# 1/rms folded into x at the split in two of four FFNs, with the silu read from PSUM

## The chip, the cores and the metric

The kernel runs on one core of one Trainium2 chip. The metric is the device time of one execution in microseconds, as the median of several runs. Its engines are TensorE (PE in the rows, its weight loads PEld), VectorE (DVE), ScalarE (ACT), GpSimd (POOL) and SyncE (SP), which issues all DMAs here. Each runs its own instruction stream in program order; they meet only at semaphores.

## What is computed

A trunk of two layers over 1024 prompt tokens and 8 decoded samples, with a model width of 1024. Layer 0 mixes tokens with gated linear attention and retention, layer 1 with an mLSTM and a gated linear recurrence (RG-LRU); behind each mixer stands a SwiGLU FFN of inner width 2816. Cut to what the change touches:

```python
def rmsnorm(x, g):
    y = x * lax.rsqrt(jnp.mean(x * x, axis=-1, keepdims=True) + EPS)
    return y * g

def swiglu(h, w_up, w_down):
    g, u = jnp.split(h @ w_up, 2, axis=-1)
    return (jax.nn.silu(g) * u) @ w_down

x = x + mix
x = x + swiglu(rmsnorm(x, norm_ffn[layer]), ffn_w_up[layer], ffn_w_down[layer])
```

All of it is fp32 in and out.

## The kernel before

**Layout.** x lies transposed in SBUF: features on partitions in 8 tiles (`KT`), tokens along the row. The tokens are cut in two blocks, A with 512 tokens and B with 512 tokens and the 8 samples (`W = (512, 520)`). A product with full precision is made of three passes: each operand is split into a rounded high part and the low remainder, and PE adds high·high, low·high and high·low (`dense`, L720; `down`, L774). So an output tile of 128 features, a *unit*, is 24 matmuls in A and, since 520 columns are cut into two pieces of 260, 48 in B.

**Weights.** They come in blocks of 128x1024 through 4 slots. SP issues the DMA (L569), ACT makes the high part `wh` (L1065), POOL the low part `wl` (L1319).

**Norm.** 1/rms depends on the token, that is on the column, and the gain g on the feature. Before the change x is split as x·g, without 1/rms, for every product: `x_split` on ACT makes the high part (`xh`, L1075) and the square (L1079), `x_split` on DVE the low part (`xl`, L1495), and POOL adds up the squares (L1329, L1331). PE adds them over the partitions with a matmul by ones (L817), and ACT turns the sum to 1/rms (`rs`, L1106 and L1108). DVE then multiplies each output unit by `rs` as it takes it out of PSUM (`by_rs`, L1482; L1484 where a scale joins it).

**FFN.** An up group is 4 units: gate 0, up 0, gate 1, up 1 (`("up", L, X, g, q)`, q from 0 to 3). For a gate unit DVE writes `sq` = PSUM · rs (L1482), ACT applies silu in place (L1181), POOL multiplies by rs once more (L1422), which is the factor that the up unit lacks; DVE multiplies the up unit's PSUM by it (`hf`, L1711). ACT and DVE split `hf` into `hidh` (L1186) and `hidl` (L1717). The 8 units of `down` follow, and DVE adds each to x (L1698). There are 11 groups (`NG`) in each of the four FFNs.

**The order of the work.** `order()` writes out one list of steps; every engine walks it and does its part of each step. `Plan` gives each unit its PSUM banks (4 in turn; a unit of A takes one, a unit of B two) and the count for which PE waits before it may write there again. The two blocks are interleaved, so that the scan of one runs under the FFN of the other. Around the change the list reads: out(0, B) with the split for norm 4; the projections of layer 1 for A; FFN(0, B), under which A's mLSTM runs; out(1, A) with the split for norm 6; the projections of layer 1 for B; FFN(1, A), under which B's mLSTM runs.

**The projections** are 1 small unit and 24 units (`IN1` gives their order; I count them i = 0 to 23). The RG-LRU runs inside them: for each of its four tiles j, the convolution `rc` on DVE (L1849 to L1862, result `xc`) stands after unit i = 2+4j; the two gate matmuls `rg` on PE (L806), taken out of PSUM by ACT (`rR`, `rI`, L1239), after i = 4+4j; the first part of the recurrence `ru` (ACT L1245 to L1248, DVE L1888 and L1890) after i = 5+4j; the second (ACT's square root L1251, DVE L1893 to L1908) after i = 6+4j, ahead of the next `rc`. The four rg of a block are rg(0) to rg(3) below.

## Time and profile before

| | us |
|---|---|
| median of 3 runs | 2537.85 |
| the three runs | 2533.5, 2537.85, 2540.03 |
| the profiled execution, whole | 2540.39 |
| its span, first to last instruction | 2538.6 |
| PE busy | 2463.8 (97%) |
| DVE, ACT, POOL busy | 997.7, 932.3, 1247.9 |
| mean granted TensorE clock | 0.987 of full speed |

The span is the time from the first to the last instruction of the profiled execution; 1.79 us lie around it. Busy time of an engine leaves out its waits. Times within the execution are counted from the start of the span.

### The profile page before, as it was taken

To read this page: it belongs to the slowest core of one execution; us is meant where nothing else is said; L and a number is where in the kernel's file an instruction comes from. 1 tells how busy PE (TensorE), PEld (TensorE's weight loads), DVE (VectorE), ACT (ScalarE), POOL (GpSimd) and SP (SyncE) were. 2 spreads that over 40 slices of the span, in tenths; PEclk is the share of its full clock that TensorE was granted. 3 is DMA by queue.
4 is the path that set the end of the run, shared out by engine and by line. 5 is a ranking of instruction groups with operands and counts; after the bars stand their busy time and mean duration, and the time that the engine had idled before them with its cause. 6 is when DMAs were issued, how large, how long until landed. Compare 5 with 4: busy or idle time off the path is not lost.

```text
span 2538.6 us, 36778 instructions
## 1 busy us (share of the span) xinstructions
PE 2463.8 (97%) x15570; PEld 2207.5 (87%) x15570; DVE 997.7 (39%) x1705; ACT 932.3 (37%) x1217; POOL 1247.9 (49%) x667
## 2 busy tenths in 40 slices
PE   8999999899999999999999898999999999999997
PEld 5889997688877887999999888988887779999997
DVE  3513245334434534443343633544433354222223
ACT  5342345243323455433333345444432234222223
POOL 2645456455544644444445563343445456544453
PEclk9999999999999999999999999999999999999998
DMA  4222232322323222222222232222232323222222
GB/s 165 92 80 75 67 129 87 115 72 70 113 83 108 86 92 85 91 76 92 91 73 95 68 106 72 79 92 81 83 127 85 106 87 115 92 92 92 92 84 84
DMA packets 73347, 233.18 MB, mean 92 GB/s; under 512 B 8768, under 2 KB 12896, under 8 KB 73184
## 3 DMA queue, kind: packets, MB, share of 16 engines
q1 hardware_dynamic: 73184, 230.82, 27.6%
q8 instruction: 124, 2.03, 0.3%
q14 instruction: 39, 0.32, 0.0%
HBM read 221.74 MB, written 9.05 MB: 91 GB/s over the span
## 4 chain that ended last, share of the span: by engine, by line
PE 68%; DVE 5%; issue 2%; ACT 2%; POOLq 2%; POOL 1%; DVEq 1%; DMA 1%; ACTq 0%; SPq 0%
PE ps L720 46%; PE ps L774 16%; POOLq L1325 1%; DMA wr<-in_wblk 1%; ACT wh L1065 1%; DVE mixl L1688 1%; PE ps L806 0%; DVE mixl L1690 0%; POOL rsB L1331 0%; POOL wl L1319 0%; PE ps L882 0%; PE ps L923 0%; PE ps L920 0%; PE ps L987 0%; DVE sq L1482 0%
## 5 line engine op out<-in xcount | busy, mean ns | idle before, releaser
L1319 POOL TENSOR_TENSOR wl<-wr,wh 128x1024 fp32r<-128x1024 f32 x393 | 942.4, 2410 | 645.0 <-ACT wh L1065 644.3
L720 PE MATMUL ps<-xh,wh 128*128 128x260 f32 (+2 forms) x3296 | 887.0, 323 | 7.8 <-ACT rR L1239 5.1
L720 PE MATMUL ps<-xh,wl 128*128 128x260 f32 (+2 forms) x3296 | 874.8, 320 | 0.0
L720 PE MATMUL ps<-xl,wh 128*128 128x260 f32 (+2 forms) x3296 | 873.6, 320 | 0.0
L720 PEld LDWEIGHTS ps<-xh,wh 128*128 128x128 f32 (+1 forms) x3296 | 546.5, 189 | 66.4 <-issue 20.1
L720 PEld LDWEIGHTS ps<-xh,wl 128*128 128x128 f32 (+1 forms) x3296 | 545.8, 188 | 45.8
L720 PEld LDWEIGHTS ps<-xl,wh 128*128 128x128 f32 (+1 forms) x3296 | 545.6, 188 | 45.5 <-issue 2.4
L1065 ACT ACTIVATE wh<-wr 128x1024 fp32r<-128x1024 f32 (+2 forms) x396 | 409.5, 1045 | 434.8 <-DMA wr<-in_wblk 431.0
L774 PE MATMUL ps<-hidh,wh 128*128 128x260 f32 (+1 forms) x1024 | 277.9, 325 | 23.1 <-ACT wh L1065 8.4
L1181 ACT ACTIVATE sq<-sq 128x512 f32<-128x512 f32 (+1 forms) x88 | 55.9, 635 | 598.6 <-DVE sq L1482 598.5
L774 PE MATMUL ps<-hidl,wh 128*128 128x260 f32 (+1 forms) x1024 | 275.1, 322 | 0.0
L774 PE MATMUL ps<-hidh,wl 128*128 128x260 f32 (+1 forms) x1024 | 274.2, 321 | 0.0
L774 PEld LDWEIGHTS ps<-hidh,wh 128*128 128x128 f32 x1024 | 170.5, 189 | 44.2 <-ACT wh L1065 11.6
L1422 POOL TENSOR_TENSOR sq<-sq,rsB 128x520 f32<-128x520 f32 x44 | 59.9, 1362 | 289.1 <-ACT sq L1181 289.1
L1422 POOL TENSOR_TENSOR sq<-sq,rsA 128x512 f32<-128x512 f32 x44 | 57.7, 1311 | 280.6 <-ACT sq L1181 280.5
L1698 DVE TENSOR_TENSOR xB<-ps,xB 128x520 f32<-128x520 f32 x184 | 128.5, 699 | 161.3 <-PE ps L774 106.4
L1698 DVE TENSOR_TENSOR xA<-ps,xA 128x512 f32<-128x512 f32 x192 | 130.5, 688 | 139.4 <-PE ps L774 89.1
L774 PEld LDWEIGHTS ps<-hidh,wl 128*128 128x128 f32 x1024 | 170.0, 188 | 15.2
L774 PEld LDWEIGHTS ps<-hidl,wh 128*128 128x128 f32 x1024 | 170.4, 189 | 13.9
L1711 DVE TENSOR_TENSOR hf<-ps,sq 128x512 f32<-128x512 f32 (+1 forms) x88 | 61.0, 694 | 280.4 <-PE ps L720 261.3
L1186 ACT ACTIVATE hidh<-hf 128x512 fp32r<-128x512 f32 (+1 forms) x88 | 55.9, 635 | 240.7 <-DVE hf L1711 240.7
L720 PE MATMUL ps<-mixh,wh 128*128 128x260 f32 (+1 forms) x384 | 103.5, 324 | 4.6 <-issue 3.7
(357 smaller groups left out, 2258.5 us busy)
## 6 DMA issues: line engine op xcount, KB each, us to landing
wr<-in_wblk SPq DMA_DIRECT2D x392, 512.0 KB, 3.7
xr<-in_xT SPq DMA_DIRECT2D x8, 260.0 KB, 5.9
xB<-in_xT SPq DMA_DIRECT2D x8, 260.0 KB, 5.8
out_yT<-xB SPq DMA_DIRECT2D x8, 260.0 KB, 2.2
xr<-in_xT SPq DMA_DIRECT2D x8, 256.0 KB, 6.3
xA<-in_xT SPq DMA_DIRECT2D x8, 256.0 KB, 5.5
Ss<-in_s_even SPq DMA_DIRECT2D x1, 2048.0 KB, 10.2
out_ss_even<-Ss SPq DMA_DIRECT2D x1, 2048.0 KB, 9.5
```

The costliest lines, as they stand in the source:

```text
L720: mm = pe.matmul(ps[0:cols, b + c, 0:n], wt[:, w], xt[:, e:e + n], start=first, stop=end)
L774: mm = pe.matmul(ps[:, b + c, 0:n], wt[:, w], xt[:, t + lo:t + lo + n], start=first, stop=end)
L1065: act.activation(wh[n % 4][:, 0:w], wr[n % 4][:, 0:w], ACT.Copy).then_inc(s_hi, 1)
L1181: act.activation(t, t, ACT.Silu).then_inc(s_si, 1)
L1186: act.activation(hidh[:, t], hf[:, t], ACT.Copy).then_inc(s_hh, 1)
L1319: pool.tensor_tensor(wl[n % 4][:, 0:w], wr[n % 4][:, 0:w], wh[n % 4][:, 0:w].bitcast(F32), ALU.subtract).then_inc(s_lo, 1)
L1325: pool.drain()
L1422: pool.tensor_tensor(t, t, rs[X][:], ALU.mult).then_inc(s_sr, 1)
L1688: v.scalar_tensor_tensor(lo, src, pcol(f"gn{L}", h), hi, ALU.mult, ALU.subtract).then_inc(s_ml, 1)
L1698: v.tensor_tensor(t, bank(pl.bank[u], X), t, ALU.add).then_inc(s_evd, 1)
L1711: v.tensor_tensor(cut(hf[:, t:t + W[X]], X), bank(pl.bank[u], X), cut(sq[q // 2][:, 0:W[X]], X), ALU.mult).then_inc(s_evd, 1)
```

## The change

`FOLDED` names two of the four FFNs, (0, B) with norm 4 and (1, A) with norm 6. For these:

- In out(0, B) and out(1, A) ACT now makes the square alone (`x_split`); DVE does nothing for them there.
- In the projections between out and the FFN, 8 steps `xf` (i = 8 to 15) and 8 steps `xg` (i = 10 to 17) are added. For `xf` DVE writes x·g·rs in fp32 (`x_scaled`, into the place of the low part), and ACT makes the high part of it (`x_scaled_hi`). For `xg` DVE makes the low part in place (`x_scaled_lo`). Within a position i they stand ahead of rc, rg and ru.
- In the FFN the gate unit is complete when PE is done: ACT applies silu from PSUM to `sq` and so frees the bank; DVE's L1482 and POOL's L1422 are gone, and the up unit is multiplied by `sq` as before. The bank counts of `Plan` follow.

The other two FFNs, (0, A) and (1, B), stay as they were. The diff, cut to its core. Of the functions in it `x_split`, `x_scaled_hi` and `hidden_gate` are ACT's, `x_scaled`, `x_scaled_lo` and `up` are DVE's:

```diff
+FOLDED = {(0, B): 4, (1, A): 6}
...
             if i == 0:
                 add(("nrm", n))
                 add(("nrv", n))
+            if 8 <= i < 16:
+                add(("xf", n, i - 8))
+            if 10 <= i < 18:
+                add(("xg", n, i - 10))
             for s in at.get(i, ()):
                 add(s)
...
-            e = "A" if k == "rg" else "D"
+            e = "A" if k == "rg" or k == "up" and x[1:3] in FOLDED and x[4] % 2 == 0 else "D"
...
-            if k in ("sm", "in", "up"):
+            if k in ("sm", "in", "up") and e == "D":
                 rs_cur[X] = count[e]
...
+        xfold = [at("xf0", [P, KT * W[A]], F32, rP + U), at("xf1", [P, KT * W[B]], F32, rSA + 2 * U)]
...
             def x_split(n, m):
                 X, g = NORMS[n]
                 src = source_ready(act, n, m)
-                if g:
-                    if n == 4:
-                        act.wait_ge(s_ss0, 16)
+                if g and n not in FOLDED.values():
...
+            def x_scaled_hi(n, m):
+                X = NORMS[n][0]
+                act.wait_ge(s_xf, KT * list(FOLDED.values()).index(n) + m + 1)
+                act.activation(tile(split_of(n)[0], m, X), tile(xfold[X], m, X), ACT.Copy).then_inc(s_xh, 1)
...
             def hidden_gate(it, X, q):    # ACT
+                t = sq[q // 2][:, 0:W[X]]
+                if it[1:3] in FOLDED:
+                    u = pl.u[it]
+                    act.wait_ge(s_unit, u + 1)
+                    if it[3]:
+                        act.wait_ge(s_evd, pl.evac["up", it[1], X, it[3] - 1, q + 1])
+                    elif it[1:3] == (1, A):
+                        act.wait_ge(s_rgo, 64)
+                    act.activation(cut(t, X), bank(pl.bank[u], X), ACT.Silu).then_inc(s_eva, 1)
+                    return
                 act.wait_ge(s_evd, pl.evac[it])
-                t = sq[q // 2][:, 0:W[X]]
                 act.activation(t, t, ACT.Silu).then_inc(s_si, 1)
...
-                elif k == "up" and v[3] % 2 == 0:
+                elif k == "up" and v[3] % 2 == 0 and (v[0], v[1]) not in FOLDED:
                     n_gates += 1
                     hidden_gate(v[1], v[3], n_gates)
...
+            def x_scaled(n, m):
+                X, g = NORMS[n]
+                if n == 4:
+                    v.wait_ge(s_ss0, 16)
+                v.scalar_tensor_tensor(tile(xfold[X], m, X), tile(x[X], m, X), pcol(g, m), rs[X][:],
+                                       ALU.mult, ALU.mult).then_inc(s_xf, 1)
+
+            def x_scaled_lo(n, m):
+                X = NORMS[n][0]
+                hi, lo = (tile(t, m, X) for t in split_of(n))
+                v.drain()
+                v.wait_ge(s_xh, KT * XI[n] + m + 1)
+                v.tensor_tensor(lo, tile(xfold[X], m, X), hi.bitcast(F32), ALU.subtract).then_inc(s_xl, 1)
...
             def up(it, L, X, g, q, n):
                 if q % 2 == 0:
-                    v.drain()
-                    if (L, X, g, q) == (1, A, 0, 0):
-                        v.wait_ge(s_rgo, 64)
+                    if (L, X) in FOLDED:
+                        return
+                    v.drain()
                     by_rs(it, sq[q // 2][:, 0:W[X]], X)
                 else:
                     u = pl.u[it]
-                    v.wait_ge(s_sr, n)
+                    if (L, X) in FOLDED:
+                        v.wait_ge(s_eva, pl.evac["up", L, X, g, q - 1])
+                    else:
+                        v.wait_ge(s_sr, n)
```

How it moves instructions shows best in the projections of layer 1 for B. ACT's instructions from the first part of the recurrence ahead of rg(2) to rg(2)'s first result, before (wh are weight blocks, rT at L1251 is the square root of the recurrence, rR the result of rg):

```order
L1248 ACTIVATE rR<-rR,cl 128x520
L1065 ACTIVATE wh_50<-wr_58 128x1024
L1251 ACT_TABLE_LOAD
L1251 ACTIVATE rT<-rT 128x520
L1065 ACTIVATE wh_51<-wr_59 128x1024
L1065 ACTIVATE wh_52<-wr_60 128x1024
L1239 ACT_TABLE_LOAD
L1239 ACTIVATE rR<-ps,par 128x520
```

The same stretch now (L1113 is `x_scaled_hi`; the other lines are the same instructions, some 20 lines further down):

```order
L1269 ACTIVATE rR<-rR,cl 128x520
L1074 ACTIVATE wh_50<-wr_58 128x1024
L1113 ACTIVATE xh_69<-xf_79 128x512
L1272 ACT_TABLE_LOAD
L1272 ACTIVATE rT<-rT 128x520
L1074 ACTIVATE wh_51<-wr_59 128x1024
L1113 ACTIVATE xh_69<-xf_79 128x512
L1074 ACTIVATE wh_52<-wr_60 128x1024
L1113 ACTIVATE xh_69<-xf_79 128x512
L1260 ACT_TABLE_LOAD
L1260 ACTIVATE rR<-ps,par 128x520
```

Three high parts of x, each waiting for DVE's `xf`, now stand in this stretch: ahead of the square root, ahead of the second weight block and ahead of rg(2)'s result.

DVE in the same place, from the first part of the recurrence to the scan of its second part, before (qk<-ps takes a projection unit out of PSUM):

```order
L1888 TENSOR_TENSOR rI<-rI,xc_231 128x520
L1890 SCALAR_TENSOR_TENSOR rT<-rE,rT 128x520
L1484 SCALAR_TENSOR_TENSOR qk_98<-ps,rsB 128x520
L1893 TENSOR_TENSOR rI<-rI,rT 128x520
L1895 SCALAR_TENSOR_TENSOR vm_99<-rR,hl__223,rI 128x512
```

And now (L1525 is `x_scaled`, L1533 `x_scaled_lo`):

```order
L1525 SCALAR_TENSOR_TENSOR xf_79<-xA,par,rsA 128x512
L1928 TENSOR_TENSOR rI<-rI,xc_233 128x520
L1930 SCALAR_TENSOR_TENSOR rT<-rE,rT 128x520
L1507 SCALAR_TENSOR_TENSOR qk_100<-ps,rsB 128x520
L1525 SCALAR_TENSOR_TENSOR xf_79<-xA,par,rsA 128x512
L1533 TENSOR_TENSOR xl_70<-xf_79,xh_69 128x512
L1933 TENSOR_TENSOR rI<-rI,rT 128x520
L1935 SCALAR_TENSOR_TENSOR vm_101<-rR,hl__225,rI 128x512
```

An `xf` and an `xl` stand between the unit taken out and the second part of the recurrence, and an `xf` ahead of its first part. After the convolution that follows, another pair stands between the next two units taken out.

In FFN(0, B) the gate's way out of PSUM leaves DVE. DVE from the end of a down group to the mLSTM's step before:

```order
L1717 TENSOR_TENSOR hidl<-hf,hidh 128x520
L1698 TENSOR_TENSOR xB<-ps,xB 128x520 x6
L1482 TENSOR_TENSOR sq_65<-ps,rsB 128x520
L1711 TENSOR_TENSOR hf<-ps,sq_65 128x520
L1806 SCALAR_TENSOR_TENSOR Cn<-Cn,WL,ps 128x129 x4
```

DVE now:

```order
L1757 TENSOR_TENSOR hidl<-hf,hidh 128x520
L1735 TENSOR_TENSOR xB<-ps,xB 128x520 x6
L1751 TENSOR_TENSOR hf<-ps,sq_65 128x520
L1846 SCALAR_TENSOR_TENSOR Cn<-Cn,WL,ps 128x129 x4
```

L1482 is gone from in front of `hf`; on ACT the silu stands where it stood and reads `ps` instead of `sq`.

## Rows read from the trace of the kernel before

**Rows 1.** The page: busy time by engine, with its share of the span.

```profile
PE 2463.8 (97%) x15570; PEld 2207.5 (87%) x15570; DVE 997.7 (39%) x1705; ACT 932.3 (37%) x1217; POOL 1247.9 (49%) x667
```

**Rows 2.** Stretches: length, busy PE, PEld, DVE, ACT, POOL; PEclk; DMA share; GB/s.

```profile
894.00:1041.00 147.00, 147.00 (x645) 117.36 (x644) 58.06 (x78) 75.55 (x84) 63.72 (x28) 1.00 0.28 90
1041.00:1424.00 383.00, 381.73 (x3178) 380.25 (x3177) 152.69 (x270) 136.68 (x186) 179.55 (x87) 1.00 0.26 86
...
1458.00:1502.00 44.00, 43.82 (x195) 36.17 (x194) 17.94 (x18) 22.47 (x31) 32.57 (x19) 1.00 0.31 100
1502.00:1671.00 169.00, 157.84 (x1241) 153.57 (x1240) 65.29 (x108) 73.23 (x81) 63.42 (x27) 0.98 0.25 82
1671.00:2057.00 386.00, 384.28 (x1779) 313.58 (x1778) 163.10 (x320) 139.08 (x187) 184.80 (x94) 0.99 0.29 96
```

**Rows 3.** PE's waits: whole span, then 1424 to 1458.

```profile
PE ps L907 <- DVEq L1771: 2.6, 2, 1.4
...
PE ps L774 <- DVE hf L1711: 2.0, 1, 2.0
```

**Rows 4.** Groups by form; the gate's three operations in block B.

```profile
L1482 DVE TENSOR_TENSOR sq<-ps,rsB 128x520 f32<-128x520 f32 x44 | 30.8, 700 | 190.3 <-PE ps L720 180.9 <-ACT rsB L1108 9.1
L1422 POOL TENSOR_TENSOR sq<-sq,rsB 128x520 f32<-128x520 f32 x44 | 59.9, 1362 | 289.1 <-ACT sq L1181 289.1
L1181 ACT ACTIVATE sq<-sq 128x520 f32<-128x520 f32 x44 | 28.1, 639 | 317.6 <-DVE sq L1482 317.6
```

**Rows 5.** Groups by form: nearest kin of the added operations.

```profile
L1968 DVE SCALAR_TENSOR_TENSOR xA<-xA,par,rsA 128x512 f32<-128x512 f32 x8 | 5.4, 739 | 0.0
L1495 DVE SCALAR_TENSOR_TENSOR xl<-xA,par,xh 128x512 fp32r<-128x512 f32 x24 | 34.7, 1453 | 6.5 <-ACT xh L1075 6.5
L1075 ACT ACTIVATE xh<-xA,par 128x512 fp32r<-128x512 f32 x24 | 17.1, 710 | 0.8 <-DVE xA L1698 0.8
```

**Rows 6.** Timeline of A's projections, DVE, ACT and PE, up to rg(2).

```profile
967.07 0.69 DVE L1484 SCALAR_TENSOR_TENSOR qk<-ps,rsA 128x512 f32<-128x512 f32 x1 [2.35 <-PE ps L720]
968.30 1.00 DVE L1893 TENSOR_TENSOR rI<-rI,rT 128x512 f32<-128x512 f32 x1 [0.55 <-ACT rT L1251]
972.33 4.37 DVE L1854 SCALAR_TENSOR_TENSOR xc<-vm,par,xc 128x511 f32<-128x511 f32 x3
...
966.35 1.28 ACT L1251 ACT_TABLE_LOAD   x1
967.64 0.63 ACT L1251 ACTIVATE rT<-rT 128x512 f32<-128x512 f32 x1
...
977.75 1.88 PE L806 MATMUL ps<-xc,wrg 128*128 128x512 f32 x4
```

**Rows 7.** Timeline of B's projections, DVE and POOL, up to rg(2).

```profile
1585.54 0.70 DVE L1484 SCALAR_TENSOR_TENSOR qk<-ps,rsB 128x520 f32<-128x520 f32 x1 [3.67 <-PE ps L720]
1586.56 1.00 DVE L1893 TENSOR_TENSOR rI<-rI,rT 128x520 f32<-128x520 f32 x1 [0.32 <-ACT rT L1251]
...
1596.11 2.39 DVE L1856 SCALAR_TENSOR_TENSOR xc<-cvt,par,xc 128x3 f32<-128x3 f32 x1
...
1599.17 0.68 DVE L1482 TENSOR_TENSOR qk<-ps,rsB 128x520 f32<-128x520 f32 x1
...
1596.13 2.35 POOL L1319 TENSOR_TENSOR wl<-wr,wh 128x1024 fp32r<-128x1024 f32 x1 [2.01 <-ACT wh L1065]
```

**Rows 8.** PE's waits in B's projections, 1502 to 1671.

```profile
PE ps L720 <- ACT rR L1239: 5.1, 2, 2.6
PE ps L806 <- DVE qk L1484: 2.4, 1, 2.4
```

**Rows 9.** A stretch at the lower clock, and two pieces of the chain, 48 matmuls each.

```profile
1572.50:1575.80 3.30, 3.30 (x17) 3.30 (x16) 0.00 (x0) 3.22 (x5) 3.30 (x2) 0.50 0.02 5
...
1385.57 5.77 PE ps L720 x48
1572.22 7.53 PE ps L720 x48
```

More of the change, by code:

```diff
@@ L488, in build @@
             "whi", "wlo", "unit", "evd", "eva", "xh", "xl", "sq", "acc", "nrm", "nq"))
-        (s_lod, s_sq0, s_acc0, s_sqe, s_acce, s_nrme, s_rse) = (sem(n) for n in (
-            "wlod", "sq0", "acc0", "sqe", "acce", "nrme", "rse"))
+        (s_xf, s_lod, s_sq0, s_acc0, s_sqe, s_acce, s_nrme, s_rse) = (sem(n) for n in (
+            "xf", "wlod", "sq0", "acc0", "sqe", "acce", "nrme", "rse"))
         (s_si, s_sr, s_hh, s_hl, s_ga, s_mh, s_ml, s_fin) = (sem(n) for n in (
@@ L1268, in _ @@
                     x_first_square(v[0])
+                elif k == "xf":
+                    x_scaled_hi(*v)
                 elif k == "xe":
@@ L1488, in x_split @@
                 X, g = NORMS[n]
-                if not g:
+                if not g or n in FOLDED.values():
                     return
@@ L1993, in _ @@
                     x_first_square(z[0])
+                elif k == "xf":
+                    x_scaled(*z)
+                elif k == "xg":
+                    x_scaled_lo(*z)
                 elif k == "dh":
@@ L2029, in _ @@
                 elif k == "up":
-                    n_gates += z[3] % 2
+                    n_gates += z[3] % 2 and (z[0], z[1]) not in FOLDED
                     up(it, *z, n_gates)
```

## The prediction

> **What bounds the kernel.** I read the page first: PE is busy for 97% of the span, the other engines for half of it or less [rows 1]. So work saved on DVE, ACT or POOL shows in the time only where PE waits for it, and work added there costs only where it makes PE wait. The busy time by stretch says where that is. In the body of FFN(0, B) PE is busy for 381.73 of 383 us, in that of FFN(1, A) for 384.28 of 386; in out(1, A) for 43.82 of 44; in the projections of A for all 147 us. Only the projections of B leave it idle, for 11.2 of 169 us [rows 2]. So the change takes work from stretches where PE does not wait, and adds work to a stretch where it does. Next come the waits, to see what the few idle us are made of, then the timelines of the two projections, since the price there is one of order and not of load.
>
> **What it removes.** In each of the two FFNs 22 gate units lose DVE's multiplication (0.70 us) and POOL's (1.36 us) [rows 4]: 44 x 0.70 = 31 us of DVE, 44 x 1.36 = 60 us of POOL. Nearly all of it is worth nothing. The bound in the body is PE, with 1.3 and 1.7 us of idle time in all. If that cover were gone, the chain from gate unit to `hf` would be 0.70 + 1.36 = 2.1 us shorter each time. What it is worth stands at two places. At the head of each FFN the mLSTM's rows on DVE hold up PE, 2.6 us in two waits; after it PE waits 2.0 us for `hf` where FFN(0, B) ends [rows 3]. At the head one L1482 leaves the queue in front of these rows, and a POOL operation that stands beside them: between 0 and all of 2.6; I take 1.4, two times 0.70. At the two ends the silu comes 0.7 us earlier and POOL's weight block starts up to 1.36 us earlier: between 0 and 4, I take 1.6. Together **-3.0**.
>
> **What the silu from PSUM adds.** The bank of a gate unit is now freed by ACT. PE needs it back two units later in B. ACT waits 317.6 us for L1482 ahead of 44 silus [rows 4], 7 us each: it is ready before the unit is, so the bank comes free as early as now. In the body I cost it at **0**; what hides it is ACT's idle time. The silu is a read of PSUM, as L1482 is.
>
> **What leaves the out stages.** 16 high parts on ACT (0.71 us) and 16 low parts on DVE (1.45 us) [rows 5], 35 us in all. PE has 0.2 us of idle time in out(1, A) [rows 2], so **0**; next late there is nothing.
>
> **What the projections get.** In each: 8 `xf` and 8 `xl` on DVE, 8 `xh` on ACT, no DMA. An `xf` reads x, g and rs; its kin is the final norm, 0.74 us. But the same kind of operation, the old `xl`, took 1.45 us in the mean [rows 5]. The difference is POOL: a DVE operation on SBUF that is issued while POOL works on a weight block ends with POOL's. L1856 on 128x3 elements took 2.39 us, from 1596.11 to 1598.50, and POOL's `wl` ran from 1596.13 to 1598.48 [rows 7]. So one added operation is between 0.74 us and 0.74 + 2.35 = 3.1; I take 0.74 for those on the path and keep the other end for the range. The Trainium skill (SBUF — State Buffer, "SBUF: two separate sides") makes a rule of it that speaks against this change: DVE and POOL take a shared port pair for a whole instruction, and DVE needs it with two SBUF inputs. By it each `xf` and `xl` can be held up, while the L1482 that goes, with one input in PSUM, can't; the sum with one hold-up on each of the four paths below would be 4 x 2.35 = 9.4 us higher.
>
> *A, up to rg(2).* Now DVE takes unit i = 10 out (967.07, 0.69 us) and starts the recurrence's second part at 968.30, when ACT's square root has ended; the convolution behind it ends at 976.70 and PE comes to rg(2) at 977.75 [rows 6]. So there are 1.05 us of slack. After the change ACT has an `xh` ahead of that square root, and it waits for an `xf` that waits for the unit taken out: 967.76 + 0.74 + 0.71 (`xh`) + 1.28 (table load) + 0.63 (square root) = 971.12, against 968.30: 2.8 us late, 1.8 more than the slack. Upstream, `xf` and `xh` of i = 9 stand in the same way ahead of the exponentials of the first part, and delay unit 10's way out by another 1 to 2 us. I take 3.1 us of stall for rg(2) and the same for rg(3), where the same steps stand; rg(0) and rg(1) have at most an `xf` behind their convolution. **+6.2**; the ends are 0 (the slack is larger than here) and 10.
>
> *B, up to rg(1) to rg(3).* A unit takes two banks here, so PE's rg must have the two units before it taken out. DVE works nearly without a gap from 1585.54 to 1599.85 [rows 7], 14.3 us for three units taken out, in which PE computes two. PE waits 2.4 us for it at rg(2), and 2.4 at rg(3), a second row of the same kind; and 5.1 in two waits for ACT's `rR` [rows 8]. At rg(1) an `xh` (0.71) now stands on ACT ahead of `rR`: +0.7. At rg(2) the path is: second part of the recurrence no sooner than 1586.24 + 0.74 + 0.71 + 1.28 + 0.63 = 1589.6 instead of 1586.56, +3.0; then `xf` and `xl` between the next two units taken out, +1.5. Against that, the weight block whose `wl` holds up L1856 is made later, since ACT's `xh` waits in front of it: -1.5. That leaves 3.0 for rg(2). For rg(3) it is the same, and its ACT queue gains one more `xh` ahead of `rR`: 3.7. **+7.4**; the ends are 2 and 13.
>
> *Clock.* When PE ran again after one of these waits its clock was 0.50 of full speed, 1.2 instead of 2.4 GHz, for at least 3.3 us: 48 matmuls took 7.53 us and not 5.77 [rows 9], 1.8 us more. The mean clock of 0.98 over the 169 us of B's projections [rows 2] makes two such stretches (2 x 3.3 x 0.5 / 169 = 0.02) for the waits there, so not every wait has one. One more such stretch: **+1.8**, between -1 and +5.
>
> One rule of the skill would make the paths longer. The table load took 1.28 us and the square root followed 0.01 us behind it (966.35 + 1.28 = 967.63, start 967.64) [rows 6]. The Trainium skill (ScalarE: Activation LUTs, "What ACT_TABLE_LOAD costs") adds a drain and has 2.66 us for a switch; by that the four paths would be 4 x 1.38 = 5.5 us longer. The sum goes by the row.
>
> **Sum:** -3.0 + 6.2 + 7.4 + 1.8 = +12.4 us on the profiled execution's 2540.39, that is 2552.8. This execution lies 2.5 us above the median of the runs, so against the median it is 2537.85 + 12.4 = **2550**. About 0.3% (7.6 us) is what a measurement of this kernel can tell from no change; the forecast is slower by 0.5%.
>
> **Rivals.**
> *1. The projections absorb it; not slower.* DVE is busy for only 58 of 147 us in A's projections and 65 of 169 in B's [rows 2], so 16 operations of 0.74 us, 12 us, fit in by load. If ACT's square root does not wait as I work out, and DVE has its second part done within the 1.05 us of slack at rg(2) of A, PE notices nothing; in B the evacuations would stay as late as now. It decides at the point where the delay of L1893 falls below 1.05 us; the order of ACT's instructions speaks against it. Then -3.0 and the 0.7 at rg(1) remain: 2537.85 - 2.3, some 2536.
> *2. Only one block pays.* A's slack holds, as a hold-up by POOL that now falls on the convolution (4.37 us for three operations of some 0.74 each [rows 5, 6]) moves elsewhere; only B's two waits grow: -3.0 + 7.4 = 2542. For it speaks that hold-ups move as soon as anything does; against it that the 2.8 us are counted without any.
> *3. Hold-ups between DVE and POOL multiply.* One on each of the four paths and two more stretches at the lower clock: 12.4 + 9.4 = 2560. For it speaks the mean of 1.45 us of the old `xl`; against it that ACT, held up by `xh`, hands POOL its blocks later, when DVE is past. The skill's rule on the port pair, named above, would make this the regular case.
> *4. The change does not do what it says* would be that the moved split is waited for by the FFN's first unit. It is ready at i = 17, six units ahead; I give it nothing.
>
> **How the numbers follow.** Forecast (2545 to 2557): 0.50. Rival 2 (2539 to 2545): 0.25. Rival 1 (2534 to 2538): 0.14. Rival 3 (2557 to 2564): 0.11. The range takes in the lower bound of the sum, -3 + 0 + 2 - 1 = -2, so 2536, and most of rival 3: 2536 to 2562, with about 1 in 10 below and 1 in 10 above. Slower by over 0.3% is above 2545.5: nearly all of the forecast and rival 3, 0.60. Faster by over 0.3% is below 2530.2 and would take more than all the idle time that the removed work can end: 0.04, as a tail of rival 1. Within 0.3%: 0.36.
>
> **What would show it.** In the profile after: L1482 on `sq` 44 times instead of 88 and L1422 44 instead of 88; no new wait of PE in the bodies of FFN(0, B) and FFN(1, A), which stay at PE's pace; out(1, A) as long as before. In the projections PE's waits for L806 in A, where there are none now, at rg(2) and rg(3), of 2 to 4 us each; in B waits of 5 to 6 us there instead of 2.4; L1893's kin starting 2.8 us or more after its unit is taken out instead of 0.5. Wrong would be the step on ACT's order, if A's projections still take 147 us; the step on what is hidden, if either FFN body gets shorter by more than 2 us or PE waits there for ACT's silu; and the whole, if the time falls below 2536.

## The result, and the profile after

| | us |
|---|---|
| after, median of 13 runs | 2547.07 (2544.07 to 2549.34) |
| before, median of 13 runs | 2539.9 (2533.5 to 2545.56) |
| ratio after / before, 95% interval | 1.0030 (1.0021 to 1.0038) |
| profiled execution after, whole and span | 2547.07, 2545.3 |

The change makes the kernel 7.2 us slower by the medians, 6.7 us by the two profiled executions. +12.4 was forecast, and a time of 2550 us. The page of the profile after, first part:

```profile
span 2545.3 us, 36711 instructions
PE 2468.8 (97%) x15570; PEld 2214.8 (87%) x15570; DVE 967.9 (38%) x1677; ACT 930.1 (37%) x1217; POOL 1189.0 (47%) x623
```

Against [rows 1], POOL has 59 us less to do, as the prediction counted. DVE's 30 us less are a balance: 31 us of gate operations and 25 us of low parts left, 36 us of `xf` and `xl` came, and some 10 us more went because operations that stayed were held up less. PE has as many matmuls as before but 5.0 us more of busy time: the same work at a lower clock, as the granted clock by stage shows below. The groups by form, after:

```profile
L1445 POOL TENSOR_TENSOR sq<-sq,rsB 128x520 f32<-128x520 f32 x22 | 28.8, 1309 | 153.0 <-ACT sq L1202 153.0
L1199 ACT ACTIVATE sq<-ps 128x520 f32<-128x520 f32 x22 | 13.3, 604 | 125.4 <-PE ps L729 125.3
L1533 DVE TENSOR_TENSOR xl<-xf,xh 128x520 fp32r<-128x520 f32 x8 | 11.7, 1459 | 0.7
L1525 DVE SCALAR_TENSOR_TENSOR xf<-xB,par,rsB 128x520 f32<-128x520 f32 x8 | 7.1, 890 | 0.0
```

The change does what it says: POOL's gate multiplication is down from 44 to 22 for block B [rows 4], and 22 silus read PSUM in its place. ACT waits for PE before them (125.3 us), not PE for ACT. Of the added operations the `xf` cost what their kin cost (0.75 us in the median, 0.74 [rows 5]) but for one, held up to 1.87; an `xl` took 1.45 us in the mean, and 0.70 in the median of the 16.

Where the time went. I cut both executions at the end of the last PE work of each stage, all in us. "FFN" here runs to the end of its last down group but one, and so holds the head, the body and most of the end. The last group itself is left out: in FFN(0, B) it took 16.1 us before and 16.0 after, in FFN(1, A) 11.1 and 11.0.

| stage | before | after | difference |
|---|---|---|---|
| projections of A | 144.3 | 150.9 | +6.6 |
| FFN(0, B) | 400.9 | 396.1 | -4.8 |
| projections of B | 167.9 | 180.9 | +13.0 |
| FFN(1, A) | 404.8 | 399.7 | -5.1 |
| the rest | | | -3.0 |

The first four make +9.7. The rest is -1.6 and -1.5 in the projections of layer 0 and +1.5 in the last FFN, which the change does not touch, and -1.5 in out(0, B) (51.8 to 50.3), which loses a split. The split is not the cause: in the kernel before, one stretch of 3.4 us at a clock of 0.50 lies in out(0, B), worth 1.7 us, and it lies there in every experiment below but one too, without the split; it is missing in this execution and in the repetition of the change, although PE waits 3.15 us ahead of it in all of them. Single stages shift by some 1.5 us between executions of like code, so none of these is put down to the change. The stretches of the execution after, in the columns of [rows 2]:

```profile
893.00:1044.00 151.00, 146.53 (x626) 115.59 (x625) 71.53 (x93) 76.90 (x89) 62.61 (x27) 0.99 0.26 88
1044.00:1421.00 377.00, 377.00 (x3141) 375.78 (x3140) 135.01 (x246) 134.11 (x182) 149.14 (x64) 1.00 0.25 86
...
1500.00:1682.00 182.00, 165.94 (x1240) 159.87 (x1239) 75.64 (x124) 75.78 (x86) 63.30 (x27) 0.92 0.23 76
1682.00:2063.00 381.00, 380.58 (x1766) 311.40 (x1765) 150.24 (x297) 137.87 (x187) 157.38 (x73) 0.99 0.29 97
```

Both FFN bodies now leave PE idle for 0.4 us together. A's projections, where PE never waited, have 4.5 us of idle time. In B's, PE's idle time rose from 11.2 to 16.1 us and its busy time from 157.8 to 165.9, at a mean clock of 0.92 instead of 0.98 [rows 2]: of +13.0 us, 4.9 are waits and 8.1 are the same matmuls at a lower clock. PE's waits after, first in A's projections, then in B's:

```profile
PE ps L815 <- issue: 4.5, 2, 3.1
...
PE ps L729 <- ACT rR L1260: 6.9, 3, 3.1
PE ps L815 <- DVE qk L1505: 4.0, 2, 3.2
PE ps L815 <- DVE qk L1507: 3.1, 1, 3.1
PE ps L815 <- DVE gt L1505: 1.4, 1, 1.4
PE ps L815 <- DVE vm L1505: 0.6, 1, 0.6
```

L815 is the rg matmul, L806 before; before there were five such waits in B, of 11.2 us in all; two of the rows are in [rows 8]. The two waits in A are those at rg(2) and rg(3). The longest stretch in B at the lower clock, by window:

```profile
1601.20:1611.30 10.10, 8.02 (x32) 6.97 (x31) 4.18 (x4) 5.22 (x7) 4.93 (x2) 0.50 0.00 0
```

In all, the records of B's projections show 0.50 for 27.3 us, in four stretches of 3.4, 6.8, 10.2 and 6.8; before it was 6.8 us in two.

The path to rg(2) in A after, DVE and then ACT, to be read against [rows 6]. The stage begins 4.8 us earlier here (out(0, B) ended at 892.2 and not at 897.0), so 4.8 is to be added for the comparison:

```profile
957.47 1.87 DVE L1525 SCALAR_TENSOR_TENSOR xf<-xB,par,rsB 128x520 f32<-128x520 f32 x1
...
963.36 0.68 DVE L1507 SCALAR_TENSOR_TENSOR qk<-ps,rsA 128x512 f32<-128x512 f32 x1
963.96 0.75 DVE L1525 SCALAR_TENSOR_TENSOR xf<-xB,par,rsB 128x520 f32<-128x520 f32 x1
964.81 2.72 DVE L1533 TENSOR_TENSOR xl<-xf,xh 128x520 fp32r<-128x520 f32 x1
967.99 0.69 DVE L1933 TENSOR_TENSOR rI<-rI,rT 128x512 f32<-128x512 f32 x1 [0.46 <-issue]
968.75 3.27 DVE L1935 TENSOR_TENSOR_SCAN vm<-rR,rI 128x512 f32<-128x512 f32 x1
...
973.75 2.40 DVE L1894 SCALAR_TENSOR_TENSOR xc<-vm,par,xc 128x511 f32<-128x511 f32 x3
```

```profile
959.38 0.64 ACT L1113 ACTIVATE xh<-xf 128x520 fp32r<-128x520 f32 x1 [2.79 <-DVE xf L1525]
...
965.45 1.28 ACT L1272 ACT_TABLE_LOAD   x1
966.75 0.64 ACT L1272 ACTIVATE rT<-rT 128x512 f32<-128x512 f32 x1
```

ACT now stands idle 2.79 us for an `xf` ahead of the recurrence's first part, and the second `xh`, at 964.75, stands ahead of the table load of its second. The second part, L1933, starts 3.95 us after the end of the unit taken out (967.99 less 963.36 + 0.68) where it was 0.5. The three operations of the convolution, which took 4.37 us beside POOL [rows 6], took 2.40; the hold-up had moved to `xl` (2.72 for 0.70) and to the scan (3.27 for 1.23 before).

### The profile page after: what moved, and what is told of

Read it like the earlier page. It is cut to its first block, busy times and chain, and to the rows that moved or that the text cites. A ratio compares the mean times of both kernels' runs of the same rounds, so it can differ in the third digit from the quotient of the medians.

```text
span 2545.3 us, 36711 instructions
## 1 busy us (share of the span) xinstructions
PE 2468.8 (97%) x15570; PEld 2214.8 (87%) x15570; DVE 967.9 (38%) x1677; ACT 930.1 (37%) x1217; POOL 1189.0 (47%) x623
## 4 chain that ended last, share of the span: by engine, by line
PE 70%; DVE 3%; issue 3%; POOLq 2%; POOL 2%; ACT 1%; DMA 0%; DVEq 0%; ACTq 0%; SPq 0%
PE ps L729 49%; PE ps L783 16%; POOLq L1348 1%; POOL wl L1342 1%; DMA wr<-in_wblk 0%; ACT wh L1074 0%; POOLq L1360 0%; PE ps L815 0%; POOL rsB L1354 0%; PE ps L932 0%; PE ps L929 0%; PE ps L891 0%; PE ps L996 0%; PE ps L871 0%; PE ps L958 0%
## 5 line engine op out<-in xcount | busy, mean ns | idle before, releaser
L1735 DVE TENSOR_TENSOR xB<-ps,xB 128x520 f32<-128x520 f32 x184 | 128.4, 699 | 167.8 <-PE ps L783 107.4
L1202 ACT ACTIVATE sq<-sq 128x512 f32<-128x512 f32 (+1 forms) x44 | 28.0, 636 | 326.8 <-DVE sq L1505 326.8
L1199 ACT ACTIVATE sq<-ps 128x520 f32<-128x520 f32 (+1 forms) x44 | 26.4, 601 | 247.3 <-PE ps L729 247.2
L729 PE MATMUL ps<-mixh,wl 128*128 128x260 f32 (+1 forms) x384 | 101.4, 318 | 0.0
```

Of the source, the lines that this page charges most:

```text
L729: mm = pe.matmul(ps[0:cols, b + c, 0:n], wt[:, w], xt[:, e:e + n], start=first, stop=end)
L1199: act.activation(cut(t, X), bank(pl.bank[u], X), ACT.Silu).then_inc(s_eva, 1)
L1202: act.activation(t, t, ACT.Silu).then_inc(s_si, 1)
L1735: v.tensor_tensor(t, bank(pl.bank[u], X), t, ALU.add).then_inc(s_evd, 1)
```

## The experiments

Each experiment's ratio is to the kernel before, run on the same chip, with its 95% interval; stage times are from one profiled execution each. In the edits "..." stands for lines left out. "The pairs" are the steps `xf` (which also carries ACT's `xh`) and `xg` (`xl`) of one tile.

**1. The change once more.** It has no edit. It asks whether the stages above are the kernel's or one execution's.

> The change itself once more, beside the others on the same chip: ratio 1.002 to 1.004 to before, A's projections 6 to 7 us longer and B's 10 to 13, FFN(0, B) 4.8 and FFN(1, A) 5.1 us shorter. B's may differ by the number of stretches at the lower clock behind its waits: 27 us of them in the first profile, 7 before the change.

2547.93 us, ratio 1.0027 (1.0017 to 1.0036). The four stages come out at +6.6, -4.8, +12.8 and -4.9, the stretches at 0.50 in B's projections at 3.4, 6.8, 10.2 and 6.8 again, and PE's wait in A at 4.4 us in two. So both sides of the balance are properties of the order.

**2. The fold in one FFN alone.**

```
-FOLDED = {(0, B): 4, (1, A): 6}
+FOLDED = {(0, B): 4}
...
-            if 8 <= i < 16:
+            if n in FOLDED.values() and 8 <= i < 16:
                 add(("xf", n, i - 8))
-            if 10 <= i < 18:
+            if n in FOLDED.values() and 10 <= i < 18:
                 add(("xg", n, i - 10))
...
                     v.drain()
+                    if (L, X, g, q) == (1, A, 0, 0):
+                        v.wait_ge(s_rgo, 64)
                     by_rs(it, sq[q // 2][:, 0:W[X]], X)
```

> Only FFN(0, B) is changed, with its xf and xg in A's projections; FFN(1, A) and B's projections are as before. If the stages pay separately, A's projections are 6 to 7 us longer than before, FFN(0, B) is 4 to 5 us shorter, and the rest is equal: +1 to +3 us, ratio 1.0003 to 1.001. If what is saved in one stage is only handed to the next wait, FFN(0, B) gains nothing when B's projections behind it are as before.

2541.33 us, ratio 0.9999 (0.9990 to 1.0009). A's projections +6.6, FFN(0, B) -4.8, B's projections at 167.0: one side's price and gain, and the price does not spill into B's projections. FFN(1, A) took 408.3 us in this profile, 3.5 more than before. The clock there was at 0.50 for 17.0 us and not 10.2, which is worth those 3.5; why it was lower stays open.

The mirror, with `FOLDED = {(1, A): 6}`:

> Only FFN(1, A) is changed, with its xf and xg in B's projections at the change's positions; FFN(0, B) and A's projections are as before. If the stages pay separately: B's projections 12 to 14 us longer than before, FFN(1, A) 5 us shorter, +8 us in all, ratio 1.003. If half of B's price in the change came from A's projections ahead of it (another phase of the weights and of POOL), B's projections are only 5 to 8 us longer here.

2547.26 us, ratio 1.0023 (1.0013 to 1.0032). B's projections +12.9, FFN(1, A) -5.3, the other two as before (144.3 and 400.8). By the four stages the halves add up, +1.8 and +7.6 against +9.7: nearly the whole loss is the half that splits A's x inside B's projections.

**3. Where the steps stand.** The same work in all three; the place differs. First, called the late version below, the `xf` two at a time behind units 18 to 21 and the `xg` behind 20 to 23, when all four rg are done:

```
-            if 8 <= i < 16:
-                add(("xf", n, i - 8))
-            if 10 <= i < 18:
-                add(("xg", n, i - 10))
             for s in at.get(i, ()):
                 add(s)
+            if 18 <= i < 22:
+                add(("xf", n, 2 * i - 36))
+                add(("xf", n, 2 * i - 35))
+            if 20 <= i < 24:
+                add(("xg", n, 2 * i - 40))
+                add(("xg", n, 2 * i - 39))
```

> xf and xg moved behind the recurrence of each projections stage: xf in pairs behind units 18 to 21, xg in pairs behind units 20 to 23, so that ACT's and DVE's queues ahead of rg(0) to rg(3) are those of before. All else as in the change. If it is the order that costs (the high part waits in front of the square root, the pair stands in front of the convolution), the projections of A and B go back to what they were before the change (144 and 168 us by the last unit's end, after it 151 and 181), while the FFNs keep what they gained (-4.8 and -5.1 us): some 10 us below before, ratio 0.996. If it is the load, the 48 added operations and their hold-ups with POOL wherever they stand, the projections stay 5 to 20 us longer and the ratio is 1.000 to 1.003.

2534.54 us against 2541.85, ratio 0.9968 (0.9958 to 0.9979): faster than both kernels. A's projections are back at 144.3 with no wait of PE, both FFNs keep their gain up to the last down group (396.1 and 399.6), and B's projections take 170.4. The last group of FFN(0, B) took 18.1 us here instead of 16.1, at a clock of 0.50 for 6.8 us where before it had none, so that this FFN as a whole is 2.8 us shorter than before and not 4.9. PE's waits in B's projections, then the `xl`, with least, median and greatest ns:

```profile
PE ps L731 <- ACT rR L1262: 5.1, 2, 2.6
PE ps L817 <- DVE qk L1509: 2.4, 1, 2.4
PE ps L817 <- DVE qk L1507: 2.3, 1, 2.3
...
L1535 DVE TENSOR_TENSOR xl<-xf,xh x16: 692/700/2723, 1025.6 to 1670.5; 128x520 fp32r<-128x520 f32 x8, 128x512 fp32r<-128x512 f32 x8
```

With one more of 1.4 us these are the waits of before. An `xl` can still be held up to 2.72 us, and now nobody waits for it. So the load of the 48 operations on DVE and ACT costs nothing of PE's waits in itself; the place cost all of it. Of the 2.5 us that B's projections still take longer, none is waiting: the clock was low for 13.6 us there and not 6.8. And with the steps in these same places the two kernels of experiment 4 took 167.8 and 163.9 us there, so the 2.5 are not a fixed price of the 48 operations.

Second, the same units as in the change, but behind the recurrence's steps of that unit instead of ahead of them:

```
+            for s in at.get(i, ()):
+                add(s)
             if 8 <= i < 16:
                 add(("xf", n, i - 8))
             if 10 <= i < 18:
                 add(("xg", n, i - 10))
-            for s in at.get(i, ()):
-                add(s)
```

> The same positions i as in the change, but xf and xg stand behind rc, rg and ru of that position instead of ahead of them. If ACT's square root and the convolution that follow are what is delayed, PE's waits for rg(2) and rg(3) in A go (3.3 and 1.5 us after the change, none before), so A's projections are within 2 us of before; in B a pair still stands between the units that rg(2) needs taken out, so 2 to 6 us stay of the 13 there. In all 3 to 8 us below the change. If it is load or hold-ups, it stays within 2 us of the change.

2534.59 us, ratio 0.9978 (0.9967 to 0.9988), more below the change than the 3 to 8 us expected. No wait of PE in A's projections (144.3); B's take 170.9, with 0.5 us more of waits than before and 13.6 us at the lower clock. The step did not have to go to the end of the stage; going behind the recurrence's step of the same unit was enough. This tells the two theories of the price apart: the load on the two queues is unchanged, and only who stands ahead of whom differs.

Third, ACT's high part alone moved behind the recurrence, as a step of its own, with DVE's `xf` left in place and `xl` one unit later:

```
             if 8 <= i < 16:
                 add(("xf", n, i - 8))
-            if 10 <= i < 18:
-                add(("xg", n, i - 10))
+            if 11 <= i < 19:
+                add(("xg", n, i - 11))
             for s in at.get(i, ()):
                 add(s)
+            if 10 <= i < 18:
+                add(("xa", n, i - 10))
...
-                elif k == "xf":
+                elif k == "xa":
                     x_scaled_hi(*v)
```

> DVE's xf stand where the change has them; ACT's high parts become a step of their own, two positions later and behind rc, rg and ru, and xg one position later than in the change. DVE's load ahead of the convolution is that of the change. If ACT's queue is the cause, L1893's kin starts again as soon as 0.3 to 1.8 us after its unit is taken out, and A's waits at rg(2) and rg(3) shrink from 3.3 and 1.5 us to under 1 us each, B's by 2 us each: 5 to 9 us below the change. If DVE's own 1.5 us in front of the convolution is the cause, A's and B's projections stay within 2 us of the change.

2542.53 us, ratio 1.0007 (0.9998 to 1.0016). It is a half cure: of the 19.6 us that both projections had gained in length, 10.9 are left. In A the wait at rg(2) is gone, but the one at rg(3) is 2.4 us where the change had 1.4 and under 1 was expected; A's projections take 150.0, B's 173.1. So ACT's queue is a part of the cause, and not the whole. The timeline of DVE, then POOL, ahead of rg(3) in A:

```profile
998.29 0.55 DVE L1893 TENSOR_SCALAR xc<-vm,par 128x512 f32<-128x512 f32 x1
998.91 4.41 DVE L1896 SCALAR_TENSOR_TENSOR xc<-vm,par,xc 128x511 f32<-128x511 f32 x3
...
1000.43 2.35 POOL L1344 TENSOR_TENSOR wl<-wr,wh 128x1024 fp32r<-128x1024 f32 x1 [2.79 <-ACT wh L1076]
```

DVE comes to the convolution 103.8 us after the start of the stage, in the late version 101.0 (996.53 less 895.5), and there meets a second weight block of POOL: 4.41 us for three operations that took 2.41 in the late version. PE then waits 2.4 us. So a delay on DVE alone, by `xf` and `xl` ahead of the recurrence, is enough for a wait: DVE was 2.8 us late where this convolution began and 4.8 where it ended, and POOL's block made the difference of 2.0.

**4. What the gain is made of.** Both kernels are the late version with one of the two removed operations put back in each gate unit of the two FFNs. First POOL's multiplication, by `rs`, behind ACT's silu (the up unit is then multiplied by 1/rms once too often, which changes the result and not the work):

```
+            def hidden_gate_same(L, X, g, q):
+                t = sq[q // 2][:, 0:W[X]]
+                pool.wait_ge(s_eva, pl.evac["up", L, X, g, q])
+                pool.tensor_tensor(t, t, rs[X][:], ALU.mult).then_inc(s_po, 1)
...
-                        v.wait_ge(s_eva, pl.evac["up", L, X, g, q - 1])
+                        v.wait_ge(s_po, 22 * list(FOLDED).index((L, X)) + 2 * g + q // 2 + 1)
```

> e1_late, with POOL's operation on each gate kept: ACT applies silu from PSUM, then POOL multiplies by rs in place (so these two FFNs get a factor 1/rms too much), and DVE's up unit waits for it. DVE's L1482 stays gone. What the FFNs lose against e1_late is POOL's share of the gain. If DVE's place ahead of the mLSTM's rows and of the last hf is what counted, both FFNs stay 4 to 5 us shorter than before. If POOL's 1.3 us in front of the weight blocks and its hold-ups of DVE counted, the gain falls to 1 to 3 us per FFN. I expect about half of it: 2 to 3 us per FFN, ratio to before 0.998 to 0.999.

2535.18 us, ratio 0.9979 (0.9967 to 0.9990). FFN(0, B) takes 398.1 and FFN(1, A) 402.9, that is 2.0 and 3.3 more than in the late version. Second, DVE's operation, a plain copy out of PSUM, with ACT's silu in place behind it; DVE frees the gate's bank again:

```
-            e = "A" if k == "rg" or k == "up" and x[1:3] in FOLDED and x[4] % 2 == 0 else "D"
+            e = "A" if k == "rg" else "D"
...
-                    act.activation(cut(t, X), bank(pl.bank[u], X), ACT.Silu).then_inc(s_eva, 1)
+                    act.wait_ge(s_evd, pl.evac[it])
+                    act.activation(t, t, ACT.Silu).then_inc(s_po, 1)
...
+                        v.tensor_copy(cut(sq[q // 2][:, 0:W[X]], X), bank(pl.bank[pl.u[it]], X)).then_inc(s_evd, 1)
...
-                        v.wait_ge(s_eva, pl.evac["up", L, X, g, q - 1])
+                        v.wait_ge(s_po, 22 * list(FOLDED).index((L, X)) + 2 * g + q // 2 + 1)
```

> e1_late, with DVE's way out of PSUM kept: DVE copies the gate unit to sq, ACT applies silu in place, and POOL has nothing to do with it. The result is the reference's. What the FFNs lose against e1_late is DVE's share. With the shares adding up, this and e6_pool_kept lose together what the removal gained, 4.8 and 5.1 us; I expect 2 to 3 us of gain per FFN to be left here too. If the gain stays at 4 to 5 us here, it is POOL's alone.

2536.69 us, ratio 0.9982 (0.9969 to 0.9994). FFN(0, B) takes 398.8 and FFN(1, A) 404.1: 2.7 and 4.5 more. PE's waits where FFN(0, B) ends, 1415 to 1440, in the late version, with POOL's operation kept, and with DVE's kept:

```profile
PE ps L785 <- DVE xB L1737: 1.1, 1, 1.1
```

```profile
PE ps L785 <- DVE xB L1744: 1.4, 1, 1.4
PE ps L785 <- DVE hf L1760: 1.2, 1, 1.2
```

```profile
PE ps L785 <- DVE hf L1753: 1.8, 1, 1.8
PE ps L785 <- DVE xB L1732: 1.4, 1, 1.4
```

The wait for `hf` is there with either of the two (1.2 and 1.8, before 2.0 [rows 3]) and gone only without both. DVE ahead of it, with POOL's operation kept, then DVE and POOL with DVE's kept:

```profile
1418.01 5.60 DVE L1736 TENSOR_TENSOR mixl<-vm,mixh 128x512 fp32r<-128x512 f32 x2 [1.84 <-ACT mixh L1190]
```

```profile
1418.58 5.26 DVE L1724 TENSOR_TENSOR mixl<-vm,mixh 128x512 fp32r<-128x512 f32 x2 [1.57 <-ACT mixh L1190]
1418.10 5.18 POOL L1339 TENSOR_TENSOR wl<-wr,wh 128x1024 fp32r<-128x1024 f32 x2 [3.71 <-ACT wh L1076]
```

These two `mixl` took 3.07 us in the late version. So POOL's multiplication is not needed for the long hold-up: with it gone and DVE's copy kept, POOL still ran two weight blocks beside both. What counts is when POOL's blocks run against `mixl`, and either operation is enough to set that. At the heads it is the other way round: the waits of PE, at L907 before [rows 3], are gone in both versions, so there it was enough to remove either one. The shares therefore do not add up. In FFN(1, A) they sum to 7.8 against a gain of 5.2, and 1.7 us of each are one more stretch at 0.50 (13.6 us in all against 10.2). And with its last down group FFN(0, B) takes 414.2 us in the late version, 414.0 with POOL's operation kept and 414.9 with DVE's, as the low clock in that group is found in the late version alone: there the waits show what each operation does, and the length of the whole FFN does not.

**5. B's rg later.** B's evacuations hold up rg whatever the split does [rows 8], so I moved rg in B behind one more unit, and with it both parts of the recurrence, on top of the late version (`X` is 0 for A and 1 for B, so A stays as it was):

```
+            d = X
-            at.setdefault(4 + 4 * j, []).extend([("rg", X, j, 0), ("rg", X, j, 1)])
-            at.setdefault(5 + 4 * j, []).append(("ru", X, j, 0))
-            at.setdefault(6 + 4 * j, []).append(("ru", X, j, 1))
+            at.setdefault(4 + 4 * j + d, []).extend([("rg", X, j, 0), ("rg", X, j, 1)])
+            at.setdefault(5 + 4 * j + d, []).append(("ru", X, j, 0))
+            at.setdefault(6 + 4 * j + d, []).append(("ru", X, j, 1))
```

> e1_late, and in B's projections alone rg and both parts of the recurrence stand one unit later (rg after i = 5+4j, ru after 6+4j and 7+4j; rc stays). PE then does one more unit, 5.8 us, before it needs the convolution. If PE's waits in B are the convolution's and the evacuations' lateness at rg, as read, its waits at the rg (1.4, 2.4 and 2.3 us in e1_late) go, and those for ACT's rR (5.1 us) stay or shrink, with them up to two stretches at the lower clock: B's projections 5 to 9 us shorter than in e1_late, ratio to before 0.994 to 0.996. If the rg's lateness is only shifted with it, since the recurrence's second part now stands behind the next convolution on DVE, B's projections stay within 2 us of e1_late.

2527.62 us against 2541.36, ratio 0.9944 (0.9930 to 0.9957), the fastest of all. PE's waits in B's projections:

```profile
PE ps L818 <- DVE qk L1510: 4.5, 1, 4.5
PE ps L732 <- ACT rR L1263: 2.5, 1, 2.5
```

Five waits, of 11.2 us together, have become two, of 7.0; the stage takes 164.1 us. Other than expected, the waits at rg did not all go: one of 4.5 us stands at rg(1). The late version once more, on the same chip:

> e1_late once more, beside e9_rg_later on the same chip: ratio to before 0.996 to 0.998, A's projections 144.3 us, FFN(0, B) 4.8 and FFN(1, A) 5.1 to 5.3 us shorter than before; B's projections between 164 and 171 us, as they were where the recurrence was not touched (167.9, 170.4, 167.8, 163.9 us).

2530.96 us, ratio 0.9959 (0.9945 to 0.9973), B's projections 170.5. The stage is 6.4 us shorter with the later rg, in one profile each, and the kernel 3.3 us by the medians. Six runs of each do not settle the latter: the two intervals overlap.

## Why the prediction was right and where it was wrong

The sign, and a time inside the range, came out, but the sum is made of two errors that partly cancel. In profiled executions: -9.9 in the two FFNs where -3.0 was forecast, and +19.6 in the two projections where +15.4 was (6.2, 7.4 and 1.8 for the clock). That is +9.7 against +12.4; the rest is the 3.0 us in the other stages. That the time came within 3 us of 2550 is luck in part: the three runs it was counted from had a median 2 us below that of the 13, and the change itself is some 5 us smaller than forecast.

Two of its sums do not follow from its own terms. The lower end of the range takes -3.0 for what is removed, but the bounds given for that go to -6.6, so the lower end was 2532 and not 2536; the heads and ends came out at -9.6, beyond even that. And rival 3 names two more stretches at the lower clock, which its 2560 leaves out.

**What it removes: the step that failed.** Both FFNs, taken with head and end, got shorter by more than the 2 us that the prediction had named as the sign that the step on what is hidden is wrong. The bodies between head and end run alike but for 0.3 us, so PE does cover them; mis-sized are the two terms at their borders, both of which came out beyond their upper bound. "Between 0 and all of 2.6; I take 1.4" for the heads: they gave 1.5 and 1.6, since the waits went whole and some 0.4 us more with them; and since they also go with DVE's operation kept, the 0.70 of L1482 is not what they are made of. "Between 0 and 4, I take 1.6" for the ends: they gave 3.3 and 3.2. At the end of FFN(1, A), 2057 to 2098, PE waited in the kernel before:

```profile
PE ps L774 <- POOL wl L1319: 1.1, 1, 1.1
PE ps L774 <- DVE xA L1698: 1.0, 1, 1.0
```

Both are gone after. The kernel before, end of FFN(0, B), DVE and POOL:

```profile
1423.59 5.56 DVE L1690 TENSOR_TENSOR mixl<-vm,mixh 128x512 fp32r<-128x512 f32 x2 [1.57 <-ACT mixh L1176]
...
1422.17 1.30 POOL L1422 TENSOR_TENSOR sq<-sq,rsB 128x520 f32<-128x520 f32 x1 [2.75 <-ACT sq L1181]
1423.42 5.18 POOL L1319 TENSOR_TENSOR wl<-wr,wh 128x1024 fp32r<-128x1024 f32 x2
```

And after:

```profile
1422.65 3.07 DVE L1727 TENSOR_TENSOR mixl<-vm,mixh 128x512 fp32r<-128x512 f32 x2 [2.16 <-ACT mixh L1188]
1426.39 0.70 DVE L1751 TENSOR_TENSOR hf<-ps,sq 128x520 f32<-128x520 f32 x1 [0.66 <-PE ps L729]
...
1422.18 2.39 POOL L1342 TENSOR_TENSOR wl<-wr,wh 128x1024 fp32r<-128x1024 f32 x1 [3.51 <-ACT wh L1074]
1425.08 2.90 POOL L1342 TENSOR_TENSOR wl<-wr,wh 128x1024 fp32r<-128x1024 f32 x1 [0.51 <-ACT wh L1074]
```

POOL's multiplication stood ahead of two weight blocks that ran without a gap; both `mixl` were held beside them, 5.56 us for two, and `hf` came behind. Without it a block starts in its place, a gap follows, `mixl` costs 2.5 us less, and `hf` waits for PE, not PE for `hf`. Experiment 4 shows that DVE's operation alone brings the same two blocks without a gap. The prediction counted the operations' own 0.70 and 1.36 us and not the hold-ups that hang on when POOL starts. It used these only on the side of the price.

**The silu from PSUM: 0, right.** PE waits nowhere in the bodies for ACT, and the silu took 0.604 us from PSUM against 0.639 from SBUF. **The out stages: 0, right** (out(1, A) took 44.8 us and 44.9 before; out(0, B) is spoken of above).

**A's projections: the place and mechanism right, the size 6.2 for 6.6, of which 4.5 waits.** At rg(2) the forecast was 3.1 and PE waited 3.1. By the rows: the unit is taken out 1.1 us late (forecast 1 to 2), L1933 comes another 3.4 after it (forecast 2.8) and is itself 0.3 shorter, the hold-up that leaves the convolution (-2.0) returns in the scan (+2.0), and the slack of 1.05 comes off, 3.2 in all. The path is the forecast's, its delay 0.3 us larger, and that the hold-ups behind L1933 cancelled was not foreseen. The table load took 1.28 us and the square root began 0.02 behind it, so the price without a drain was right. At rg(3) it was 1.4 and not 3.1: there no `xf` was held up behind POOL's block, unit 14 was out in time, and "the same where the same steps stand" was too simple. One stretch of 3.4 us at 0.50 (1.7 us) makes up most of the difference; the prediction had 1.8 us for the clock in all and did not say where.

**B's projections: place right, sizes wrong in both terms.** Waits came to +4.9, not +7.4. At rg(2) and rg(3) the waits ahead of the matmul grew by 0.8 each (3.1 and 3.2, where 2.4 [rows 8] and 2.4 stood), not by 3.0. The other 3.3 us are 1.8 more on `rR`, of which 0.5 at rg(1), where 0.7 was forecast, and 1.3 as a new wait at rg(2), and two short new waits within rg(2) and rg(3) (0.8 and 0.6). The chain of work ahead of the new wait on `rR` at rg(2), with start and length of each piece:

```profile
1600.01 0.66 DVE xf L1525
...
1600.76 0.69 DVE xl L1533
...
1602.06 0.67 DVE xf L1525
...
1602.75 0.02 ACT xh L1113
...
1603.40 1.28 ACT L1260
1604.70 0.70 ACT rR L1260
```

`xf` to `xh` to the table load to `rR`: the order is as forecast, and so are the prices (the `xh`, of which the chain shows the first 0.02 us, ran from 1602.75 for 0.63, where 0.71 was taken). The clock term was mis-sized: +1.8 for the kernel, and 8.1 in B alone. The prediction had priced one more stretch of 3.3 us for both projections; in B alone there were 20.5 us more at 0.50, and around waits that follow one another the clock stayed there for up to 10.2 us.

**The rivals.** The first (the projections absorb it) falls with the two waits in A; the late version shows that its load argument holds for the same operations in another place. The second (only B pays) falls too. The third (hold-ups multiply) is right in kind. The Trainium skill (SBUF — State Buffer, "SBUF: two separate sides") has DVE and POOL take a shared port pair for a whole instruction, whichever starts first. The trace agrees on both kinds: of the 132 operations of L1505, with one input in PSUM, 25 ran wholly beside a weight block of POOL and none took over 0.702 us; of the 16 `xl`, with both inputs in SBUF, 7 began beside one and 6 of these took 2.66 us or more, so that the 16 took 12.0 us more than 16 times 0.70. Hold-ups did multiply, by 13 us of DVE time with one `xf`, but most of them fell beside the path or took the place of another one, and the 9.4 us were not seen.

What stays open: why B's projections in the change have exactly those four low stretches, and why a low stretch follows a wait in one kernel and not in another with the same wait (out(0, B), and the last down group of FFN(0, B) in the late version). The runs show the clock behind the waits and not what sets the length of a stretch.

## What to carry to other kernels

On an engine that walks one list, what a new step costs is decided by what stands behind it: ask of each added step whether a chain over two engines (here table load, square root, scan, convolution, gate matmul) queues behind it, and put it behind that chain, since the same 48 operations cost 19.6 us ahead of it and 2.5 to 3.0 behind it, nearly all of that in the clock. Price a removed operation on POOL or DVE by the hold-ups that hang on its end as well as by its own length. And where waits come one after another, count the matmuls at half the clock: in B's projections they cost 8.1 us and the added waits 4.9.

## What the runs showed of the hardware

- 4.9 us of additional waits in B's projections brought 8.1 us of additional busy time of PE, at a clock of 0.50 for 27.3 us instead of 6.8. The half that folds FFN(1, A) alone and the repetition of the change showed the same four stretches.
- The same wait of PE, 3.15 us ahead of out(0, B), was followed by a stretch of 3.4 us at 0.50 in the kernel before and in nine of ten experiments, and by none in both executions of the change. The stage took 1.5 us less without it.
- A silu of 128x520 from PSUM took 604 ns and from SBUF 639; with 128x512 it was 598 and 632.
- POOL's hold-up of DVE also falls on a scan (3.27 us for 1.23), on an operation with one tensor input (L1893, a scale of 128x512, 2.44 us in the late version for 0.55) and on three columns (a copy of 128x3, 2.36 us for 0.16).
